# Gate and up weights of a mixture of experts read as one 16 KB run per partition, with renumbered contraction rows

### Which function is being tuned?

```python
def hier_moe(u, ...):
    ...                                                  # expert numbers and weights of each token
    xs = xf[tok_sorted]                                  # tokens sorted by expert
    h1 = lax.ragged_dot(xs, w_gate, group_sizes)         # w_gate: 32 x 1024 x 512
    h2 = lax.ragged_dot(xs, w_up, group_sizes)           # w_up:   32 x 1024 x 512
    act = jax.nn.silu(h1) * h2
    ys = lax.ragged_dot(act, w_down, group_sizes)        # w_down: 32 x 512 x 1024
    ...                                                  # weighted sum back to the tokens
```

### What does the change do?

The 1024 contraction rows of gate and up are numbered p*8 + k instead of k*128 + p, so that each partition holds eight neighbouring rows of the matrix, one run of 16 KB in DRAM where there were eight of 2 KB. The destination in SBUF is written as one row of 4096 floats per partition; its bytes are in the same place as before. To match, transpose k of the tokens takes columns k, k+8, k+16, ... of `x_tile` instead of 128 neighbouring columns. The down weights and the number of instructions stay.

```diff
-        eg_v = a["moe_w_gate"].rearrange("l (g i) (k p) n -> (l g) i p k n", p=P, g=NG)
-        eu_v = a["moe_w_up"].rearrange("l (g i) (k p) n -> (l g) i p k n", p=P, g=NG)
+        eg_v = a["moe_w_gate"].rearrange("l (g i) (p k) n -> (l g) i p (k n)", p=P, g=NG)
+        eu_v = a["moe_w_up"].rearrange("l (g i) (p k) n -> (l g) i p (k n)", p=P, g=NG)
...
+            def row_weights(view, q):
+
+                g, i = q % NG, q // NG
+                return view[ds(g, 1), ds(i, 1)].rearrange("g i p n -> p (g i n)")
+
             def load_gate(q, s):
-                sp.dma_start(e_gate[s], weights(eg_v, q)).then_inc(sem(f"gate_in{s}"), 16)
+                sp.dma_start(slotw[s][:, 0:4096], row_weights(eg_v, q)).then_inc(sem(f"gate_in{s}"), 16)
 
             def load_up(q, s):
-                sp.dma_start(e_up[s], weights(eu_v, q)).then_inc(sem(f"up_in{s}"), 16)
+                sp.dma_start(slotw[s][:, 4096:8192], row_weights(eu_v, q)).then_inc(sem(f"up_in{s}"), 16)
...
                 for k in range(KD):
-                    last = tp(ps[:, 4, TS * k:TS * k + TS], x_tile[:, 128 * k:128 * k + 128], ident[TS:2 * TS, TS:2 * TS])
+                    last = tp(ps[:, 4, TS * k:TS * k + TS], x_tile.rearrange("t (p k) -> t k p", k=KD)[:, k, :], ident[TS:2 * TS, TS:2 * TS])
```

### Where does the old version spend its time?

How to read it: one execution, slowest core, us unless ns; L and a number is a source line. 1 busy time by engine, 2 the same in 40 slices (tenths; PEclk the granted TensorE clock), 3 DMA queues, 4 the chain that set the end, 5 groups by cost and what they waited for, 6 DMA issues and landing times.

```text
span 1414.3 us, 16663 instructions
## 1 busy us (share of the span) xinstructions
PE 1231.5 (87%) x6409; PEld 650.4 (46%) x6410; DVE 387.7 (27%) x799; ACT 223.7 (16%) x337; POOL 148.2 (10%) x191
## 2 busy tenths in 40 slices
PE   5679779999999998999479999999999977779930
PEld 2456334445444443455345555555555544445510
DVE  5889680033011112223511111111111100001126
ACT  1530220001100000111121111111111111111112
POOL 1200400040000000000010001110000000000037
PEclk9879989999999999999579999999999999889975
DMA  8937236110101166101659999999999999998246
GB/s 250 342 87 238 75 96 208 45 45 23 38 19 37 37 271 242 45 30 41 241 172 331 349 376 375 337 354 375 326 375 323 375 382 380 385 383 317 57 142 237
DMA packets 171947, 309.74 MB, mean 219 GB/s; under 512 B 13737, under 2 KB 73229, under 8 KB 171277
## 3 DMA queue, kind: packets, MB, share of 16 engines
q1 hardware_dynamic: 145869, 260.56, 51.9%
q10 hardware_dynamic: 19584, 26.75, 5.8%
q0 software_dynamic: 6464, 22.02, 5.3%
HBM read 278.38 MB, written 29.88 MB: 218 GB/s over the span
## 4 chain that ended last, share of the span: by engine, by line
PE 73%; SPq 10%; DVE 5%; DMA 4%; POOL 3%; ACT 2%; issue 1%; ACTq 1%; POOLq 0%; DVEq 0%
PE ps L512 38%; PE ps L703 31%; SPq L346 5%; SPq L353 3%; PE ps L723 2%; DVE arena L1007 2%; DMA arena<-in_moe_w_up_dram 2%; SPq L343 1%; SPq L270 1%; DMA H<-in_x_dram 1%; PE ps L730 1%; POOL arena L480 1%; ACT arena L831 1%; DVE work L1007 1%; POOL small L486 1%
## 5 line engine op out<-in xcount | busy, mean ns | idle before, releaser
L512 PE MATMUL ps<-arena 128*128 128x512 f32 (+4 forms) x1408 | 530.3, 538 | 18.0 <-DVE arena L1007 10.5
L703 PE MATMUL ps<-arena,gate_bc 128*64 128x256 f32 x3200 | 374.6, 393 | 34.7 <-DMA arena<-in_moe_w_up_dram 21.8
L512 PEld LDWEIGHTS ps<-arena 128*128 128x128 f32 (+1 forms) x1408 | 258.6, 196 | 283.2 <-issue 262.9
L703 PEld LDWEIGHTS ps<-arena,gate_bc 128*64 128x64 f32 x3200 | 237.7, 142 | 157.7 <-issue 57.9
L703 PE MATMUL ps<-arena,sg 128*64 128x512 f32 x800 | 182.7, 598 | 0.9 <-DVE sg L1399 0.9
L1007 DVE TENSOR_TENSOR sg<-sg,ps 128x256 f32<-128x256 f32 (+1 forms) x66 | 32.1, 486 | 495.2 <-PE ps L703 379.2
L703 PEld LDWEIGHTS ps<-arena,sg 128*64 128x64 f32 x800 | 53.2, 136 | 89.9 <-issue 86.6
L1007 DVE TENSOR_TENSOR work<-ps,gate_bc 128x512 f32<-128x512 f32 x50 | 34.6, 691 | 191.6 <-PE ps L703 191.6
L948 ACT ACTIVATE sg<-ps 128x256 f32<-128x256 f32 x50 | 19.1, 383 | 306.8 <-PE ps L703 306.8
L880 ACT ACTIVATE sg<-ps,vec 128x512 f32<-128x512 f32 x32 | 22.0, 687 | 278.5 <-PE ps L512 263.8
L953 ACT ACTIVATE gate_bc<-ps 128x512 f32<-128x512 f32 x51 | 30.4, 597 | 218.9 <-PE ps L723 218.9
(11 more groups left out here) (225 smaller groups left out, 602.0 us busy)
## 6 DMA issues: line engine op xcount, KB each, us to landing
arena<-in_moe_w_gate_dram SPq DMA_DIRECT2D x32, 2048.0 KB, 20.2
arena<-in_moe_w_up_dram SPq DMA_DIRECT2D x32, 2048.0 KB, 25.2
arena<-in_moe_w_down_dram SPq DMA_DIRECT2D x32, 2048.0 KB, 21.2
arena<-in_w_mod_dram SPq DMA_DIRECT2D x24, 1024.0 KB, 5.6
y_rows<-work ACTq DMA_DIRECT2D x100, 128.0 KB, 6.1
arena<-in_w_in_dram SPq DMA_DIRECT2D x16, 512.0 KB, 4.1
y_rows<-work ACTq DMA_DIRECT2D x4, 2048.0 KB, 15.3
H<-in_x_dram SPq DMA_DIRECT2D x4, 1024.0 KB, 13.2
```

Of the source, the lines that this page charges most:

```text
L512: last = mm(out, lhsT, rhs, start=(i == 0), stop=(i == len(pairs) - 1))
L703: last = mm(ps[TS * c:TS * c + TS, bank, 0:halves[c].shape[-1]], lhsT[c], halves[c], start=(i == 0), stop=(i == len(pairs) - 1))
```

### How fast was the old version?

| | before |
|---|---|
| median time, us | 1410.76 |
| profiled execution: its span, us | 1414.3 |
| TensorE busy, us (share of the span) | 1231.5 (87%) |
| VectorE / ScalarE / GpSimd busy, us | 387.7 / 223.7 / 148.2 |
| DMA: MB moved, GB/s over the span | 309.74, 219 |
| gate, up, down weights: median us from issue to landing (2048 KB each) | 20.2, 25.2, 21.2 |

### Faster or slower?

The edit cost 0.77% of the run time.

| | before | after |
|---|---|---|
| median time, us | 1410.61 (1408.11 to 1411.82, 4 runs) | 1420.43 (1420.03 to 1423.19, 4 runs) |
| ratio to before, 95% interval | | 1.0077 (1.0056 to 1.0098) |
| profiled execution: its span, us | 1414.3 | 1418.1 |
| TensorE busy, us | 1231.5 | 1250.1 |
| DMA packets | 171947 | 114603 |

The change made the kernel slower by 0.77%, some 11 us by the ratio and 9.8 us between the medians. (The three runs of the median given further up are among the four of before here.) Single executions differ by a few microseconds (the profiled one of before is longer than any of its timed runs), so times are compared by medians and ratios, and the profiles are used for what one operation or one expert takes.

What follows compares the result with a forecast made beforehand. It took TensorE to limit experts with several tiles and weight loads those with one. 1410.8 less 9 us from faster loads, with the stride costing next to nothing, gave 1402 us, range 1390 to 1430 us.

Steps and rivals of the forecast that it cites:

- What bounds the stage: Expert stage: TensorE limits from 750 to 1109 us, weight loads from 1109 to 1300 us, where waits total 33.6 us.
- The gain of the loads: Gate and up loads of waiting experts: 10.0 instead of 11.0 us each, 8 to 9 us over eight or nine experts.
- The rate behind it: Gate and up loads from 1109 to 1300 us: 420 instead of 380 GB/s, from longer runs measured at 415 and 426.
- The price of the stride: Token transposes on TensorE: loading columns with a step of eight floats costs next to nothing in the likeliest case.
- The count of tiles: Expert stage: some 42 of the 50 tiles lie where TensorE is the limit.
- the scale: Tiles where TensorE is the limit: each 0.1 us more per tile costs about 4 us.
- The rival it named: Token transposes: strided loads take twice as long, 24 us lost against 9 gained, 1426 us; slower by over 0.3%: chance 0.32.

### Why was the prediction wrong about the direction?

**The main cause.** The kernel got slower because the eight token transposes of each tile now load TensorE's weights with a step of eight floats. Eight such loads take 0.96 us instead of 0.57, and the eight transposes 1.09 us instead of 0.71. Over all tiles that is 55.7 instead of 36.6 us of TensorE. Where TensorE is the limit, a tile takes 12.03 us instead of 11.65. With the old loads and the stride alone the kernel took 1426.0 us against 1413.3 of before on that chip (ratio 1.0089); with the new loads and neighbouring columns it took 1403.5 us (ratio 0.9943). (In both kernels token columns and weight rows no longer match; they show times only.)

**What bounds the stage: right.** The prediction said that TensorE limits the experts of several tiles and the weights those of one tile. With the new loads alone the DMA share from 750 to 1109 us fell from 1.00 to 0.94, and TensorE started 2773 matmuls there against 2774 before: nothing gained. In the kernel after, the loads moved 399 instead of 380 GB/s from 1109 to 1300 us, and there they did gain. What the prediction did not mention is that before, the chain that ended last ran through SyncE's issues for 63.5% of that stretch. An issue of up weights took 9.50 us there and 0.58 us as one of the first loads of the stage, so most of it was not the work of issuing; and the share of the DMA engines was 1.04, so they were not short of work. No run shortens the issue and leaves the packets as they are, so how much of the gain came by way of SyncE's issues and how much by the DMA engines was not separated.

**The gain of the loads: right in size.** It forecast 1.0 us per expert and 8 to 9 us in all, from the rate that longer runs had elsewhere in the trace. The loads alone gave 0.98 us per waiting expert (16.80 against 17.78) and 8.0 us. The rate behind it fits too: 420 GB/s for gate and up, and the old 380 for the down weights, whose runs did not change, make 406 GB/s for the mixture; with the loads alone, 403 were measured between 1129 and 1272 us, all traffic counted, against 382 before. The Trainium skill, in "Perfetto Trace Analysis" (DMA Optimizations), says that growing transfers from 2 KB to 4 or 8 KB can improve throughput dramatically. The direction agrees, but the size here is small: four runs of 4 KB per partition made the kernel 0.34% faster, one run of 16 KB 0.57%.

**The price of the stride: the step that failed.** The prediction took the strided load to "cost next to nothing" in the likeliest case, with no row of a strided load to stand on. It was 0.38 us per tile. The count of tiles was about right: in the traces 33 tile steps ahead of the waits for weights and 7 behind them are 0.38 us longer each, 15.2 us together. The prediction had itself worked out the scale, that each 0.1 us per tile costs about 4 us over 42 tiles; by that scale 0.38 us on 42 tiles is 16 us, and with it and less 9 us gained the time is 1418 us. 1420.4 was measured. The rival it named, loads that take twice as long, had the mechanism right and the size somewhat high, 0.57 us per tile where 0.38 was measured. With one load at 0.20 and 0.14 us, the loads start (0.96 - 0.20)/7 = 0.109 us apart with the stride and (0.57 - 0.14)/7 = 0.061 us without, an estimate that makes a factor of 1.8.

**How the halves add up.** Alone, the stride cost 12.6 us; on top of the faster loads it cost nearly all of its 19 us (from 8.0 us under before to 10.9 us over it). Part of the reason shows in the traces. In the stretch where TensorE waits for weights, the stride alone left the pace of the experts as it was (17.83 against 17.78 us): the slow loads set it, and the longer transposes hid in the waits. With the fast loads the pace was 17.05 us with the stride, against 16.80 us without, and 16.98 us when ScalarE made the step. Over eight experts that is 0.6 to 2 us of the difference of 6 us. The intervals of the ratios are 5 to 8 us wide, so whether the rest is real was not settled.

**What tells that nothing else is in it.** With the step moved into ScalarE's copy of the token rows, the same loads and the same numbering of rows gave 1405.2 us, a ratio of 0.9943 as with the loads alone. The copy grew from 1.05 to 2.06 us and was not waited for in the loop.

### What carries over to other kernels?

When a layout change makes a load contiguous, find out which access becomes strided in exchange and which engine makes it: here 0.38 us per tile on the limiting engine, on some 40 tiles, outweighed a real gain of the DMA, while one microsecond per tile on an engine with time to spare was free. Where no row of the profile has the access that a change adds, give its price real weight: work out the loss per 0.1 us, and don't take the free case as the likeliest. A gain on DMA counts only for the tiles that wait for it, a loss on TensorE for all others.

### What did the runs show of the hardware?

- Eight weight loads of TensorE of 64 rows and 128 fp32 columns took 0.96 us with a step of eight floats and 0.57 us with neighbouring columns. Steps of two and four floats (1.17 us per eight transposes) were slightly worse than one of eight (1.09 us); with neighbouring columns it is 0.71 us. The low price of a small step that one might hope for isn't there.
- ScalarE's copy of 64 x 1024 fp32 took 1.05 us with neighbouring elements and 2.06 us when it read with a step of eight floats.
- With the DMA engines full, the time per expert fell with the number of packets (171947, 139179 and 114603 in the whole kernel): 17.78 us with runs of 2 KB, 17.47 with 4 KB, 16.80 with 16 KB.
- SyncE's issue of a load is far from constant: with runs of 2 KB an up load took 8.6 to 9.8 us before in the stretch with full DMA engines and 0.58 us as one of the first of the stage. In the kernel after, up took 1.2 to 2.5 us in the full stretch and down 0.38 us instead of 5 to 7, while gate rose from between 1.5 and 2.5 us to between 4.5 and 6.0.
- Of the 14 gate or up products that followed a wait for weights, 7 ran partly or wholly at the lower of the two clock levels in the kernel before (5.2 to 6.6 us for 32 matmuls that otherwise take 3.67; one at a mean granted clock of 0.69 took 5.25 us), 7 in the kernel after and 3 with the loads alone, though its waits were about as long (1.0 to 4.3 us). What decides this wasn't tried.
